# Neighbourhood attention: values as the stationary operand, probabilities streamed, sums from ones columns

### What does this kernel compute?

```python
s_win = jnp.einsum('brjqhd,brjkhd->bhrjqk', qg, kg).astype(jnp.float32) * scale + bias[None]
s_win = jnp.where(mask[None, None, None], s_win, NEG_INF)
s_ctx = jnp.einsum('brjqhd,bkhd->bhrjqk', qg, kc).astype(jnp.float32) * scale
p = jax.nn.softmax(jnp.concatenate([s_win, s_ctx], axis=-1), axis=-1)
o = (jnp.einsum('bhrjqk,brjkhd->brjqhd', p[..., :nw].astype(v.dtype), vg)
     + jnp.einsum('bhrjqk,bkhd->brjqhd', p[..., nw:].astype(v.dtype), vc))
```

### What does the change do?

In nv the value block of a head (128 keys by 64 channels) becomes the stationary operand and the probabilities stream, up to 512 columns at a time. The two heads of a pair write the two partition halves of one PSUM bank, so the result stands as channels by queries and no transpose is left (nt goes, with its evictions). The sums come from the same stream over a block of ones (or of the flag), 64 columns wide, in a second bank: each partition holds the sum of its own query column. VectorE takes the reciprocal of that whole bank, 128 by 512, and multiplies bank 6 by it straight into qO. V has 64 columns per head in place of 66, two blocks of 64 columns hold ones and flag. The extra keys' two matmuls of 64 queries become one over a strided 128. The order of three bias tiles is turned round, so that the staging tile of v is written by the fourth add in place of the second.

```diff
--- before.py
+++ after.py
@@ -116,28 +116,23 @@
 
 
 def na_order(l):
-    stream = []
-    for u in range(16):
-        stream += [("ns", l, u, k) for k in (0, 2, 1, 3)]
-        if u > 0:
-            stream.append(("nt", l, u - 1))
-        stream.append(("ns", l, u, 4))
+    stream = [("ns", l, u, k) for u in range(16) for k in (0, 2, 1, 3, 4)]
     out = stream[:3]
     held = []
     for n, it in enumerate(stream):
+        u, k = it[2:]
         if n + 3 < len(stream):
             out.append(stream[n + 3])
-        if it[0] == "ns":
-            if it[3] == 0 and it[2] > 0:
-                held.append(("nv",) + it[1:])
-                continue
-            out += held + [("nv",) + it[1:]]
-            held = []
-            if it[3] == 4:
-                out.append(("ne", l, it[2]))
-                if it[2] + 4 < 16:
-                    out.append(("bt", l, it[2] + 4))
-    return [("bt", l, 2), ("bt", l, 3)] + out, [[("nt", l, 15)]]
+        if u > 0 and k == 0:
+            held.append(("nv",) + it[1:])
+            continue
+        out += held + [("nv",) + it[1:]]
+        held = []
+        if k == 4:
+            out.append(("ne", l, u))
+            if u + 4 < 16:
+                out.append(("bt", l, u + 4))
+    return [("bt", l, 2), ("bt", l, 3)] + out, []
 
 
 def o_order(l, late):
@@ -253,12 +248,13 @@
 
 
 
+
 NA_PARTS = {
-    2: [(0, 0, 128, "g0", True), (1, 128, 128, "g0", True), (2, 256, 128, "g3", True), (3, 384, 128, "g3", True)],
-    3: [(0, 0, 64, "ex", False), (1, 64, 64, "ex", False),
-        (0, 128, 128, "g1", True), (1, 256, 128, "g1", True), (2, 384, 128, "g1", False)],
-    4: [(2, 384, 64, "ex", False), (3, 448, 64, "ex", False),
-        (1, 0, 128, "g2", False), (2, 128, 128, "g2", True), (3, 256, 128, "g2", True)],
+    0: [(0, 0, 512, "c", False)],
+    1: [(0, 0, 512, "c", False)],
+    2: [(0, 0, 256, "g0", True), (256, 256, 256, "g3", True)],
+    3: [(0, 0, 128, "ex", True), (0, 128, 256, "g1", True), (256, 384, 128, "g1", False)],
+    4: [(256, 384, 128, "ex", True), (128, 0, 128, "g2", False), (256, 128, 256, "g2", True)],
 }
 
 
@@ -294,7 +290,7 @@
     stream_na = {}
     for l in (1, 3):
         for it in order:
-            if it[0] in ("ns", "nt") and it[1] == l:
+            if it[0] == "ns" and it[1] == l:
                 stream_na[it] = sum(1 for k in stream_na if k[1] == l)
     na_slot = {(it[1], n): it for it, n in stream_na.items()}
 
@@ -369,8 +365,8 @@
         h1T = work[:, 0:32 * NT].rearrange("p (c t) -> p c t", c=32)
         V1d = work[:, 0:8320].rearrange("p (t h e) -> p t h e", t=8, h=8)
         Vsd = work[:, 8320:18720].rearrange("p (t h e) -> p t h e", t=10, h=8)
-        V1n = work[:, 0:8448].rearrange("p (t h e) -> p t h e", t=8, h=16)
-        Vsn = work[:, 8448:16896].rearrange("p (t h e) -> p t h e", t=8, h=16)
+        V1n = work[:, 128:8320].rearrange("p (t h e) -> p t h e", t=8, h=16)
+        Vsn = work[:, 8320:16512].rearrange("p (t h e) -> p t h e", t=8, h=16)
         kX = work[:, 16896:18944].rearrange("p (h c n) -> p h c n", h=2, c=8)
         kT = work[:, 18944:27136].rearrange("p (c t) -> p c t", c=8)
         PT = [work[:, 27136 + i * 1024:27136 + (i + 1) * 1024] for i in range(6)]
@@ -397,7 +393,7 @@
         rsn_osb = sb("rsn_osb", (128, 1040), F32)
         rsn = [rsn_osb[:, 0:512], rsn_osb[:, 512:1024]]
         osb = rsn_osb.rearrange("p (a n) -> p a n", a=8)
-        sbias = [b.rearrange("p (h n) -> p h n", h=2) for b in (rsn_osb[:, 0:1024], vst2[:, :], rs2[:, :], xs2[:, :])]
+        sbias = [b.rearrange("p (h n) -> p h n", h=2) for b in (rsn_osb[:, 0:1024], xs2[:, :], rs2[:, :], vst2[:, :])]
         sqs = [sb("sqs%d" % i, (128, 512), BF16) for i in range(2)]
         modT = sb("modT", (128, DEPTH, 48), F32)
         modv = sb("modv", (128, DEPTH, 16), F32)
@@ -437,8 +433,8 @@
         sd_mm, ex_d, av_d, ed_c, ed_u, ed_s, ed_t, ed_q, ed_ss, ed_ln, ed_rs, ed_on, ed_tr, ot_d = [
             sem(k) for k in ("sd_mm", "ex_d", "av_d", "ed_c", "ed_u", "ed_s", "ed_t", "ed_q", "ed_ss", "ed_ln", "ed_rs",
                              "ed_on", "ed_tr", "ot_d")]
-        sn_mm, add_n, ex_n, av_n, en_rz, en_on, en_tr, ot_n = [
-            sem(k) for k in ("sn_mm", "add_n", "ex_n", "av_n", "en_rz", "en_on", "en_tr", "ot_n")]
+        sn_mm, add_n, ex_n, av_n, en_rz, ot_n = [
+            sem(k) for k in ("sn_mm", "add_n", "ex_n", "av_n", "en_rz", "ot_n")]
         o_mm, o_dve = sem("o_mm"), sem("o_dve")
         f1_mm, f1_relu, f1_sq, f2_mm, f2_dve = [sem(k) for k in ("f1_mm", "f1_relu", "f1_sq", "f2_mm", "f2_dve")]
         y_st = sem("y_st")
@@ -566,13 +562,8 @@
                         for b in range(2):
                             e.dma_start(out=Vsn[:, b, :, 0:64], in_=cv_d[l, b].rearrange("p (h e) -> p h e", h=16)) \
                                 .then_inc(att_ld, 16)
-                        e.memset(V1n[:, :, :, 64:65], 1.0)
-                        e.memset(Vsn[:, 2:4, :, 64:65], 1.0)
-                        e.tensor_copy(out=Vsn[:, 0:2, :, 64:65],
-                                      in_=flagb[:, 0:32].rearrange("p (t h e) -> p t h e", t=2, h=16))
-                        e.tensor_copy(out=Vsn[:, 4:8, :, 64:65],
-                                      in_=flagb[:, 0:64].rearrange("p (t h e) -> p t h e", t=4, h=16)) \
-                            .then_inc(ones_ok, 1)
+                        e.memset(work[:, 0:64], 1.0)
+                        e.tensor_copy(out=work[:, 64:128], in_=flagb[:, 0:64]).then_inc(ones_ok, 1)
                     else:
                         for b in range(2):
                             e.dma_start(out=Vsd[:, 8 + b, :, 0:128], in_=cv_d[l, b].rearrange("p (h e) -> p h e", h=8)) \
@@ -794,12 +785,10 @@
                         e.wait_ge(k_bf, max(kth[l, 1, c, 0], kth[l, 1, c, 1]) + 1)
                     if R >= 3:
                         old = na_slot[l, R - 3]
-                        if old[0] == "ns" and old[3] < 2:
+                        if old[3] < 2:
                             e.wait_ge(ex_n, nth[old] + 1)
-                        elif old[0] == "ns":
+                        else:
                             e.wait_ge(add_n, 48 * (l // 2) + 3 * old[2] + old[3] - 1)
-                        else:
-                            e.wait_ge(ot_n, nth[old] + 1)
                     ex0 = 64 if h == 0 else 0
                     for p in range(2):
                         rows = slice(64 * p, 64 * p + 64)
@@ -834,48 +823,39 @@
                         e.wait_ge(v_bf, 16 * l + 8 + n % 80 // 5)
                         e.wait_ge(v_ex, 16 * (l // 2) + 8 + n % 80 // 5)
                     e.wait_ge(ex_n, n + 1)
-                    for p in range(2):
+                    for sums in (True, False):
                         if k == 0 and U >= 1:
-                            e.wait_ge(en_on, U)
-                        parts = [(qb, 128 * qb, 128, "c", False) for qb in range(4)] if k < 2 else NA_PARTS[k]
-                        for qb, col, w, blk, every in parts:
-                            if blk == "c":
-                                V = Vsn[:, k, 2 * c + p, 0:65]
-                            elif blk == "ex":
-                                V = Vsn[:, 2 + h, 2 * c + p, 0:65]
-                            elif every:
-                                V = V1n[:, 4 * h + int(blk[1]), 2 * c + p, 0:65]
-                            else:
-                                V = Vsn[:, 3 + 2 * h + int(blk[1]), 2 * c + p, 0:65]
-                            orow = slice(0, 128) if w == 128 else (slice(64, 128) if h == 0 else slice(0, 64))
-                            o0 = (6 + p) * 512 + qb * 66
-                            ins = e.matmul(ps[orow, o0:o0 + 65], PT[n % 80 % 6][:, p * 512 + col:p * 512 + col + w], V,
-                                           start=k == 0 and qb == 0, stop=k == 4 or (k == 3 and qb == 0 and w == 128),
-                                           skip_group_check=True)
+                            e.wait_ge(en_rz if sums else ot_n, U)
+                        for out0, col, w, blk, every in NA_PARTS[k]:
+                            for p in range(2):
+                                head = 2 * c + p
+                                if blk == "c":
+                                    V = Vsn[:, k, head]
+                                elif blk == "ex":
+                                    V = Vsn[:, 2 + h, head]
+                                elif every:
+                                    V = V1n[:, 4 * h + int(blk[1]), head]
+                                else:
+                                    V = Vsn[:, 3 + 2 * h + int(blk[1]), head]
+                                if sums:
+                                    V = work[:, 0:64] if every else work[:, 64:128]
+                                rows = slice(64 * p, 64 * p + 64)
+                                dst = ps[rows, 3072 + 512 * sums:3584 + 512 * sums]
```

(59 more changed lines are left out.)

### Where does the old version spend its time?

The page is one execution under the profiler, slowest core; times in us unless marked ns, Lnnn a source line. Parts: engine busy times, 40 slices in busy tenths (PEclk is TensorE's granted clock), DMA queues, the critical chain, the costliest instruction groups (busy, mean ns, idle before and its releaser), DMA issues.

```text
span 2127.1 us, 36990 instructions; the slowest of 8 cores (2105.6 to 2127.1 us)
## 1 busy us (share of the span) xinstructions
PE 1953.1 (92%) x13308; PEld 977.9 (46%) x13308; DVE 982.9 (46%) x1509; ACT 1112.4 (52%) x1612; POOL 316.2 (15%) x423
## 2 busy tenths in 40 slices
PE   1879999999998878999998999999999896899999
PEld 0334666444443344444443466644444344544444
DVE  0756455743133367643137845564312336664311
ACT  1757889532026677532027789954302676754300
POOL 1433111000014300000004511100000440000000
PEclk9897889999999967999999999999999997699999
DMA  9576545366436762266444675535743766324451
GB/s 170 137 129 155 118 92 101 60 118 121 78 67 136 161 195 100 60 119 120 79 70 118 157 157 106 106 66 93 129 77 67 135 160 199 115 41 79 73 113 53
DMA packets 62474, 235.40 MB, mean 111 GB/s; under 512 B 18144, under 2 KB 18272, under 8 KB 39776
## 3 DMA queue, kind: packets, MB, share of 16 engines
q0 software_dynamic: 34160, 155.29, 42.1%
q1 hardware_dynamic: 28144, 77.75, 10.4%
HBM read 350.55 MB, written 37.75 MB: 183 GB/s over the span
## 4 chain that ended last, share of the span: by engine, by line
PE 77%; ACT 8%; DVE 5%; DMA 4%; issue 4%; POOL 1%; DVEq 0%; ACTq 0%; SPq 0%; POOLq 0%
PE ps L912 21%; PE ps L898 21%; PE ps L702 9%; PE ps L765 6%; ACT work L997 5%; PE ps L886 5%; PE ps L709 4%; PE ps L852 3%; PE ps L747 3%; DMA nv<-vst 2%; DMA xT_sb<-xT 2%; PE ps L671 1%; PE ps L720 1%; ACT hT L956 1%; ACT work L1019 1%
## 5 line engine op out<-in xcount | busy, mean ns | idle before, releaser
L898 PE MATMUL ps<-hT,slab 128*128 128x512 bf16 x2048 | 446.5, 379 | 2.8 <-ACT hT L956 2.8
L912 PE MATMUL ps<-work,slab 128*128 128x512 bf16 x2048 | 443.2, 379 | 0.0
L997 ACT ACTIVATE work<-ps 128x1024 bf16<-128x1024 f32 x320 | 310.6, 1024 | 30.5 <-PE ps L747 28.9
L912 PEld LDWEIGHTS ps<-work,slab 128*128 128x128 bf16 x2048 | 200.4, 98 | 241.6
L898 PEld LDWEIGHTS ps<-hT,slab 128*128 128x128 bf16 x2048 | 199.3, 98 | 242.7 <-issue 4.6
L702 PE MATMUL ps<-hT,slab 128*128 128x512 bf16 x1024 | 260.4, 395 | 28.6 <-ACT hT L956 27.9
L765 PE MATMUL ps<-work 128*128 128x129 bf16 x2560 | 213.8, 229 | 1.5 <-DVE rsn_osb L1150 0.6
L765 PEld LDWEIGHTS ps<-work 128*128 128x128 bf16 x2560 | 155.2, 101 | 78.9 <-issue 71.9
L1229 DVE SCALAR_TENSOR_TENSOR xT_sb<-ps,modT,xT_sb 128x512 f32<-128x512 f32 x64 | 48.0, 750 | 304.0 <-PE ps L912 304.0
L702 PEld LDWEIGHTS ps<-hT,slab 128*128 128x128 bf16 x1024 | 102.8, 100 | 164.9 <-issue 57.8
L945 ACT ACTIVATE sqs<-xT_sb 128x512 bf16<-128x512 f32 x70 | 44.1, 630 | 256.7 <-DVE xT_sb L1229 225.9
(11 more groups left out here) (132 smaller groups left out, 2198.2 us busy)
## 6 DMA issues: line engine op xcount, KB each, us to landing
slab<-w_fc POOLq DMA_DIRECT2D x64, 1024.0 KB, 8.6
slab<-w_ada POOLq DMA_DIRECT2D x48, 1024.0 KB, 9.1
slab<-w_qk POOLq DMA_DIRECT2D x16, 1024.0 KB, 10.6
nk<-work SPq DMA_DIRECT2D x64, 256.0 KB, 2.5
nv<-vst SPq DMA_DIRECT2D x64, 256.0 KB, 2.8
tabs<-bias SPq DMA_DIRECT2D x16, 1024.0 KB, 6.1
hT<-bias SPq DMA_DIRECT2D x16, 1024.0 KB, 5.1
slab<-w_v POOLq DMA_DIRECT2D x8, 1024.0 KB, 8.8
```

The costliest lines, as they stand in the source:

```text
L898: ins = e.matmul(bank(n % 4), slab(it)[:, kc * 512 + (f % 4) * 128:kc * 512 + (f % 4) * 128 + 128], h3[:, kc, half(hf)], start=kc == 0, st ...
L912: ins = e.matmul(bank(g % 4), slab(it)[:, kc * 128:(kc + 1) * 128], h1T[:, kc, half(hf)], start=kc == 0, stop=kc == 31)
L997: e.activation(out=PT[n % 160 % 6], in_=ps[:, 1024 * (n % 2):1024 * (n % 2) + 1024], func=AF.Exp, scale=0.125)._wait_ge(sd_mm, n + 1).then ...
```

### How fast was the old version?

| | |
|---|---|
| time, median of three runs | 2120.63 us (2118.8 to 2251.04) |
| the profiled execution's own time | 2128.62 us |
| span of the profile (core 7, the slowest) | 2127.1 us; all cores 2105.6 to 2127.1 |
| busy over the span | TensorE 92%, ScalarE 52%, VectorE 46%, GpSimd 15% |
| chain that ended last | TensorE 77%, ScalarE 8%, VectorE 5%, DMA 4% |
| neighbourhood units in the trace | about 734 to 857 us and 1750 to 1874 us |

### Faster or slower?

Slower: a run takes 4.0% more time than it did.

The changed kernel takes 2205.30 us (median) against 2119.72 us: ratio 1.0404, 95% interval 1.0381 to 1.0428, so 85.6 us slower.

The account below looks back on a forecast made before the run. VectorE's 8.2 us per unit, with TensorE waiting for the reciprocal, was taken to bound each unit, 8.9 us likeliest. First stage: 747.9 + 1.2 + 4.5 + 15 x 8.9 = 887 against 854; twice 33, less a little, gives 2178 us (2115 to 2228).

Parts of the forecast that it names:

- The main cause: Neighbourhood stages: VectorE's reciprocal grows from 8 to 512 elements per partition and TensorE waits for it; kernel slower, chance 0.60.
- The reciprocal's length: VectorE, each unit: fixed 151 ns plus about 7 ns an element over 512 elements, estimated at 3.8 us.
- The time of a unit: Each of 15 units of a neighbourhood stage: expected 8.2 to 10 us, 8.9 likeliest.
- VectorE's work: Per unit of the neighbourhood stages: 3 x 1.22 + 3.8 + 0.69 = 8.2 us.
- allowance for waits: Per unit of the neighbourhood stages: 8.9 us taken as likeliest where VectorE needs 8.2 us, so 0.7 us for waits.
- TensorE waits for the reciprocal, as it has one accumulator bank: In each unit TensorE stands until VectorE's reciprocal, estimated at 3.8 us, is done, because only one accumulator bank exists.
- The start: Stage start: one unit's work, about 6 us per layer, goes ahead of the wait for the staging tile's stores.
- The gains on TensorE: Per unit: four transposes and probabilities' weight loads go; twenty 512-column passes come, 2.1 us if column halves overlap, else 4.3.
- The other side: Reciprocal nearly flat in size, about 0.7 us: unit about 6 us, kernel near 2080 us; faster given 0.13.

### Why was the prediction right?

The prediction was 2178 us (2115 to 2228), slower by over 2% with a chance of 0.60; the time is 2205.3 us, against 2119.7 before. The cause was foreseen, and the loss came out larger than forecast: 86 us and not 58. Point by point:

- **The main cause.** Making the sums a full 128x512 bank makes VectorE's reciprocal 512 elements long instead of 8. It takes 3.36 us and runs once in every one of the 32 units. Neither TensorE nor ScalarE has much to do meanwhile, and TensorE's granted clock is then near its lower level, 0.57 over 6.6 us in one unit. A unit takes 10.09 us in place of 6.69. With a plain copy of the same size in the reciprocal's place, everything else kept (the division is then left out), the kernel took 2073.3 us against 2114.7 for the kernel before in the same runs: 41 us faster, where the change as made is 86 us slower.
- **The reciprocal's length, estimated at 3.8 us, was 3.36 us.** The estimate divided the excess of the 8-element reciprocal (208 ns) over the fixed cost of small operations (151 ns) by 8. This is a way to price an operation that the trace shows only small; but an excess of 57 ns carries the whole estimate, so 10 ns more or less in it are 0.6 us in the result. By the measured length it is (3358 - 151) / 512 = 6.3 ns an element, where the product of the same size has 1.06. The Trainium skill (VectorE: DVE Perf Modes, First, the fixed hardware budget) says that the reciprocal is an iterative divide with a repeat count of 8. That it costs several times an ordinary operation on every element agrees with the trace; an estimate of eight times the 1.06 ns would be 8.5 ns, and the measurement, about six times, decides.
- **The time of a unit, put at 8.2 to 10 us and likeliest 8.9, was 10.09 us: the step that was sized wrong.** The prediction added up VectorE's work (8.2 us; measured 3.36 + 0.69 + 3 x 1.22 = 7.71) and allowed 0.7 us for waits. It put nothing for a change of TensorE's clock, though it had read 0.72 (the row says 0.73) in the stage. In the trace VectorE waits 2.4 us in a unit, because TensorE works near half its clock after standing. With 20 matmuls of zeros per unit that filled the reciprocal's time, the clock of the stage was 1.00, VectorE's wait for the values 0.84 us a unit, the unit 8.54 us and the kernel 2154.0 us. So the allowance for waits was about right at full clock, and the low clock cost 1.55 us a unit, 2 x 15 x 1.55 = 46.5 us. The Trainium skill (TensorE: Matmul & The Clock Gate, What's actually happening) says that half rate is the default state and that activity releases it; the trace agrees, 0.57 behind a stretch with 0.37 us of matmuls in 3.5, and 1.00 behind one that was filled. The unit ended just outside the 8.2 to 10 us, the total inside its range, with some luck: the reciprocal estimated 0.44 us too long took back 13 us of the 46.5 that were left out for the clock.
- **"TensorE waits for the reciprocal, as it has one accumulator bank" was only half of the reason.** It does stand 3.14 us for it. But with the accumulators copied out by ScalarE ahead of the reciprocal, TensorE stood 3.60 us for a bias add queued behind the reciprocal on VectorE, and the kernel took 2241.6 us.
- **The start.** Estimated at 6 us per layer; the new order of the bias tiles alone, put into the kernel before, gave 7.8 us in all, 3.9 us per layer.
- **The gains on TensorE were there, and were hidden.** Four streamed passes of 512 columns take 0.62 us at full clock, so the two column halves overlap; no transposes and no evictions are left. With the copy in the reciprocal's place a unit at full clock takes 5.72 us, where units of the kernel before that ran at full clock took 6.08 us on average.
- **The sum.** Against the kernel before: 41 us less with a copy for the reciprocal; 81 us more for the reciprocal at full clock (2154.0 - 2073.3; by the unit times 2 x 15 x (8.54 - 5.83) = 81); 46.5 us more for the clock (2 x 15 x (10.09 - 8.54)). That gives +86 us; measured +85.6. An estimate of what the 41 us are made of, from the mean times of all units: 21 us clock (30 x (6.77 - 6.08), from 0.73 before to 1.00), 11 us less work (30 x (6.08 - 5.72)) and the 8 us of the start, 40 together.

The other side, 2080 us if the reciprocal's length were nearly flat in its size, is close to the 2073 us that the kernel took with a copy of 0.69 us.

### What carries over to other kernels?

Before sums are spread over a whole bank to save a transpose, price the operation that then runs on all of them: an operation seen only on a few elements is priced by its excess over other operations of that size, element by element. Here one operation of 3.36 us on an engine that works in order stopped the whole ring of a pipeline that is one unit deep, and the wait was paid a second time, 1.55 us a unit, because TensorE's clock was low behind it. Adding up the work of the fullest engine (7.71 us) gave a lower bound for the unit, not its time (10.09 us); look at what the other engines do in the stretch after the wait, and at which clock.

### What was not expected of the hardware?

TensorE at a granted clock of 0.57 for 6.6 us of nearly unbroken work (6.47 us busy) behind a 3.5 us stretch with 0.37 us of matmuls, and the like in every unit (0.50 to 0.58 in the stage that was read), while in the stretch itself the clock was higher, 0.84 to 0.90 from the second unit on; 20 matmuls with zero weights in that stretch, 2.35 us, kept it at 1.00 and made the kernel 46.6 us faster. And a VectorE reciprocal costs 6.3 ns per element and partition, the same from SBUF (3.35 us) as from PSUM (3.36 us).
